# x and the weights of the first two panels packed k-tile by k-tile into one tensor for a gated-branch layer on eight cores

## The chip, the cores and the metric

The kernel runs on 8 cores of one Trainium2 chip, and all cores run the same program on their own slice of the tokens. The time is the device time of the slowest core, in microseconds. TensorE (PE) multiplies matrices, VectorE (DVE) and ScalarE (ACT) do elementwise work, GpSimd (POOL) a little of it, and SyncE (SP) issues most transfers. TensorE runs at one of two clock levels, 1.2 or 2.4 GHz; a granted clock of 0.50 in the profile is the lower one and 1.00 the higher one.

## What is computed

One layer of a hybrid encoder with four token-mixing branches, in fp32. The part of the reference that matters here (`D_MODEL` is 1024, the branches are 512 wide, 2048 prompt tokens and 64 sample tokens):

```
h = rmsnorm(x, g_pre[l])
proj = h @ w_in[l]
(a_u, a_v, a_z, b_a, b_b, b_z, c_x, c_z, d_b, d_c, d_x, d_z, gate_logits) = jnp.split(proj, SPLITS, axis=-1)
...
glu = b_a * jax.nn.sigmoid(b_b)
ext_b = jnp.concatenate([conv_states[l], glu], axis=1)
cb = causal_depthwise(ext_b, conv_b_w[l]) + conv_b_bias[l]
out_b = jax.nn.silu(layernorm(cb, ln_b_g[l], ln_b_b[l])) * jax.nn.silu(b_z)
...
y = merged @ w_out[l]
x = x + rmsnorm(y, g_post[l])
```

`causal_depthwise` is a convolution with 31 taps per channel.

## The kernel before, in words

**Tiling.** Each core has 264 own tokens (8 sample, 256 prompt) plus 60 halo tokens, 324 columns (`NB`). Everything lies transposed: channels on the 128 partitions, tokens along the free dimension. The contraction over 1024 channels is 8 k-tiles of 128. The work of TensorE is a list of 104 units (`UNITS`); most are panels, 128 output channels by all columns: for each k-tile three matmuls with fp32r operands (`w_hi` by `x_hi`, `w_hi` by `x_lo`, `w_lo` by `x_hi`), which together give fp32 accuracy. So a panel is 24 matmuls, and the split into high and low parts is made on the chip: ScalarE copies the weights rounded into `w_hi` (a read of `w_raw`), VectorE subtracts to get `w_lo`. The same is done with x: `xg_hi` is x times g_pre, rounded (ScalarE, `first_high`, L521), and `xg_lo` the rest (VectorE, `first_low`, L770). `w_raw`, `w_hi` and `w_lo` are rings of 7 slots, and `w_lo` lies on the place of `w_raw`.

**The start.** The first 8 units multiply x times g_pre without the norm's factor 1/rms, which is put on the results later. Meanwhile the squares of x are summed (ScalarE L525 and L553, VectorE L774, ending in `x_summed`), TensorE sums them over the channels by 16 small matmuls inside unit 3 (`all_squares`, L1040, `R_AT`), and after GpSimd's power and one spreading matmul in unit 4 VectorE makes the normed h for all later units.

**The order.** Each engine's program is written out by hand. SP issues x in five transfers (`load_x`, parts of 1, 1, 2, 2, 2 k-tiles, 1 + 324 elements a row, where the extra one is g_pre), then the weights of unit 2, the chunk tokens `xc`, unit 3, the columns `col`, units 4 to 8 and the constants. ScalarE's own queue brings the weights of units 0 and 1 in halves of 4 k-tiles (`load_half`, 256 KB each). Units 0 and 1 (`HALVED`) are done interleaved, in four blocks of two k-tiles: unit 0's 6 matmuls, then unit 1's 6. A block waits for the low part of its weight half (`half_lo_done`) and each k-tile for `xg_ready`. Before that `keep_clock(10)` (L1140) runs matmuls of ones on a spare bank while nothing has arrived, and `FILL` puts 2 and 1 more ahead of the second and third block. Each call of `keep_clock` shows as two matmuls a piece in the profile.

**The convolution.** From 117 to 260 us ScalarE makes the products of 30 taps (`tap_products`, L516: glu shifted, times the tap's weight per channel, into `tap`, two buffers of 4 by 256 elements), and VectorE adds each to the sum in PSUM (`conv_tap`, L732).

Of the kernel before, what the change touches and what calls it, by code (L numbers as in the profile page):

```python
# [198 lines left out]
X_PARTS = [(0, 1), (1, 2), (2, 4), (4, 6), (6, 8)]
X_PART = [n for n, (a, b) in enumerate(X_PARTS) for _ in range(a, b)]  # L200


def build(nc, x_t, xc_t, w_all, cols, bs_rows, lnv_rows, ws_t, pool_w, y_t, states_out, v_s):
# [11 lines left out]
    xa, xc = sb("xa", [P, KT, 1 + NB]), sb("xc", [P, KT, DEC])  # L215
    x = xa[:, :, 1:]
# [9 lines left out]
    w_lo = [sb(f"w_lo{s}", [P, DM], F32R, addr=ring_at + s * DM * 4) for s in range(SLOTS)]  # L226
    w_hi = [sb(f"w_hi{s}", [P, DM], F32R) for s in range(SLOTS)]
# [43 lines left out]
    tap = sb("tap", [P, 2, CT, PT])  # L271
# [25 lines left out]
    x_loaded = [sem(f"x_loaded{b}") for b in range(len(X_PARTS))]  # L297
# [3 lines left out]
    half_landed = [sem(f"half_landed{n}") for n in range(2 * HALVED)]  # L301
    half_hi_done, half_lo_done = sem("half_hi_done"), sem("half_lo_done")
# [64 lines left out]
    def _(sp):  # L367
        def load(u):

            if u >= SLOTS:  # L370
                sp.wait_ge(acc_done, UNIT_DONE[u - SLOTS])
            sp.dma_start(w_raw[u % SLOTS][:, :], w_all[u, :, :]).then_inc(w_landed[u % SLOTS], 16)

        def load_x(n):
            k = slice(*X_PARTS[n])
            sp.dma_start(xa[:, k, :], x_t[:, k, :]).then_inc(x_loaded[n], 16)

        for n in range(len(X_PARTS)):
            load_x(n)
# [95 lines left out]
    def _(act):  # L475
# [60 lines left out]
        load_half(1, 1)  # L536
        first_high(0)
        high_half(0, 0)
        first_high(1)
        high_half(1, 0)  # L540
        first_high(2)
        first_high(3)
        high_half(0, 1)
        first_high(4)
        first_high(5)
        high_half(1, 1)
        first_high(6)
        first_high(7)
# [84 lines left out]
    def _(dve):  # L633
# [134 lines left out]
        def first_low(k):  # L768
            dve.wait_ge(xg_hi_done, k + 1)
            dve.scalar_tensor_tensor(xg_lo[:, k, :], x[:, k, :], xa[:, k, 0:1], f(xg_hi)[:, k, :], ALU.mult,  # L770
                                     ALU.subtract).then_inc(xg_ready, 1)
# [538 lines left out]
```

## Time and profile before

| What | us |
|---|---|
| Median of 2 runs | 358.65 (351.7 to 365.6) |
| The profiled execution, slowest core | 351.65 |
| Its span on core 6, first to last instruction | 349.8 |
| Spans of the 8 cores | 347.6 to 349.8 |
| TensorE busy | 335.3 (96%) |
| VectorE busy | 275.8 (79%) |
| ScalarE busy | 208.8 (60%) |
| Chain that ended last, share of TensorE | 91% |

The profiled execution took 1.85 us more than its span. The share of the chain by engine says how much of the way back from the last instruction leads over that engine. In the 40 slices of the page TensorE is busy at nine tenths or more in all but the first two and the last, and its granted clock is below full in the second slice, from 8.7 to 17.5 us, and in the last:

```profile
PE   5899999999999999999999999999999999999990
...
DVE  1677989998876987769988998999998567887434
...
PEclk9699999999999999999999999999999999999996
```

### The profile page before, as it was taken

To read this page: it belongs to the slowest core of one execution; us is meant where nothing else is said; L and a number is where in the kernel's file an instruction comes from. 1 tells how busy PE (TensorE), PEld (TensorE's weight loads), DVE (VectorE), ACT (ScalarE), POOL (GpSimd) and SP (SyncE) were. 2 spreads that over 40 slices of the span, in tenths; PEclk is the share of its full clock that TensorE was granted. 3 is DMA by queue.
4 is the path that set the end of the run, shared out by engine and by line. 5 is a ranking of instruction groups with operands and counts; after the bars stand their busy time and mean duration, and the time that the engine had idled before them with its cause. 6 is when DMAs were issued, how large, how long until landed. Compare 5 with 4: busy or idle time off the path is not lost.

```text
span 349.8 us, 6759 instructions; the slowest of 8 cores (347.6 to 349.8 us)
## 1 busy us (share of the span) xinstructions
PE 335.3 (96%) x2586; PEld 329.2 (94%) x2586; DVE 275.8 (79%) x415; ACT 208.8 (60%) x359; POOL 52.6 (15%) x57
## 2 busy tenths in 40 slices
PE   5899999999999999999999999999999999999990
PEld 5899878999999999999999999999999999999990
DVE  1677989998876987769988998999998567887434
ACT  2774366354543888867668688888874647655100
POOL 0001522133341100000002100000000002473003
PEclk9699999999999999999999999999999999999996
DMA  6999533554444565555555565555554545553003
GB/s 120 346 307 245 204 120 121 182 179 137 166 153 148 183 196 181 181 183 178 181 176 178 171 210 188 177 173 186 184 180 155 190 154 182 180 182 120 2 0 125
DMA packets 18208, 59.66 MB, mean 171 GB/s; under 512 B 1984, under 2 KB 3392, under 8 KB 18176
## 3 DMA queue, kind: packets, MB, share of 16 engines
q1 hardware_dynamic: 17600, 58.19, 51.0%
q10 hardware_dynamic: 576, 1.05, 1.2%
q8 instruction: 20, 0.33, 0.4%
q14 instruction: 12, 0.10, 0.1%
HBM read 57.83 MB, written 1.40 MB: 169 GB/s over the span
## 4 chain that ended last, share of the span: by engine, by line
PE 91%; DVE 4%; DMA 2%; issue 0%; DVEq 0%; POOL 0%; ACT 0%; SPq 0%
PE acc L1086 83%; PE acc L1104 3%; DMA xa<-in_x_t 2%; DVE xs L820 1%; DVE w_lo L638 1%; PE acc L1067 1%; PE acc L1122 1%; PE acc L1118 1%; PE acc L1049 1%; PE acc L1140 0%; PE acc L1056 0%; DVE h_lo L826 0%; PE acc L1030 0%; PE acc L1040 0%; PE acc L1065 0%
## 5 line engine op out<-in xcount | busy, mean ns | idle before, releaser
L1086 PE MATMUL acc<-h_hi,w_hi 128*128 128x264 f32 (+2 forms) x544 | 155.9, 287 | 0.0
L1086 PE MATMUL acc<-h_hi,w_lo 128*128 128x264 f32 (+2 forms) x544 | 155.3, 285 | 0.0
L1086 PE MATMUL acc<-h_lo,w_hi 128*128 128x264 f32 (+2 forms) x544 | 155.2, 285 | 0.0
L638 DVE TENSOR_TENSOR w_lo<-w_raw,w_hi 128x1024 fp32r<-128x1024 f32 x102 | 128.2, 1263 | 12.5 <-ACT w_hi L482 3.9
L482 ACT ACTIVATE w_hi<-w_raw 128x1024 fp32r<-128x1024 f32 x102 | 107.1, 1054 | 29.2 <-DMA w_raw<-in_w_all 25.3
L1086 PEld LDWEIGHTS acc<-h_lo,w_hi 128*128 128x128 f32 x544 | 102.4, 188 | 0.1
L1086 PEld LDWEIGHTS acc<-h_hi,w_hi 128*128 128x128 f32 x544 | 102.3, 188 | 0.1
L1086 PEld LDWEIGHTS acc<-h_hi,w_lo 128*128 128x128 f32 x544 | 102.3, 188 | 0.0
L516 ACT ACTIVATE tap<-glu,col 128x256 f32<-128x256 f32 x120 | 51.0, 497 | 1.5 <-issue 0.4
L732 DVE TENSOR_TENSOR acc<-acc,tap 128x1024 f32<-128x1024 f32 x29 | 35.6, 1227 | 3.6 <-ACT tap L516 2.3
L1086 PE MATMUL acc<-out_hi,w_lo 128*128 128x264 f32 x128 | 36.3, 284 | 0.0
L1086 PE MATMUL acc<-out_hi,w_hi 128*128 128x264 f32 x128 | 36.2, 283 | 0.0
L1086 PE MATMUL acc<-out_lo,w_hi 128*128 128x264 f32 x128 | 36.1, 282 | 0.0
L426 POOL TENSOR_TENSOR out_lo<-res,out_hi 128x264 fp32r<-128x264 f32 x16 | 17.4, 1085 | 113.0 <-ACT out_hi L504 113.0
L1086 PE MATMUL acc<-xg_hi,w_hi 128*128 128x324 f32 x64 | 22.0, 344 | 4.2 <-DVE w_lo L644 2.5
L1086 PEld LDWEIGHTS acc<-out_hi,w_hi 128*128 128x128 f32 x128 | 24.1, 188 | 0.0
L1086 PEld LDWEIGHTS acc<-out_lo,w_hi 128*128 128x128 f32 x128 | 24.0, 188 | 0.0
L1086 PEld LDWEIGHTS acc<-out_hi,w_lo 128*128 128x128 f32 x128 | 24.0, 187 | 0.0
L412 POOL TENSOR_TENSOR r_col<-r_in,nhalf 88x3 f32<-88x3 f32 (+1 forms) x3 | 2.7, 905 | 126.0 <-DVEq L657 104.7
L1086 PE MATMUL acc<-xg_lo,w_hi 128*128 128x324 f32 x64 | 20.9, 326 | 0.0
L1086 PE MATMUL acc<-xg_hi,w_lo 128*128 128x324 f32 x64 | 20.7, 324 | 0.0
L493 ACT ACTIVATE sig<-acc,col 128x264 f32<-128x264 f32 x24 | 11.3, 471 | 12.9 <-PE acc L1086 12.8
(152 smaller groups left out, 411.8 us busy)
## 6 DMA issues: line engine op xcount, KB each, us to landing
w_raw<-in_w_all SPq DMA_DIRECT2D x102, 512.0 KB, 3.3
w_raw<-in_w_all ACTq DMA_DIRECT2D x4, 256.0 KB, 9.1
xa<-in_x_t SPq DMA_DIRECT2D x3, 325.0 KB, 10.4
out_y_t<-xa SPq DMA_DIRECT2D x3, 264.0 KB, 2.5
lnv<-in_lnv_rows SPq DMA_DIRECT2D x1, 512.0 KB, 11.0
col<-in_cols SPq DMA_DIRECT2D x1, 370.0 KB, 12.4
xa<-in_x_t SPq DMA_DIRECT2D x2, 162.5 KB, 6.9
bsx<-in_bs_rows SPq DMA_DIRECT2D x1, 272.0 KB, 9.7
```

What stands on the lines that cost most here:

```text
L426: pool.tensor_tensor(lo[:, c, :], src, f(hi)[:, c, :], ALU.subtract).then_inc(res_lo_done, 1)
L482: act.activation(w_hi[s][:, :], w_raw[s][:, :], ACT.Copy).then_inc(w_hi_done, 1)
L493: return act.activation(sig[:, SIG[key] % SIGS, 0:n], src, ACT.Sigmoid, bias=bias)
L516: ins = act.activation(tap[:, t % 2, c, :], glu[:, c, at:at + PT], ACT.Copy, scale=c1("conv_w", c * CK + t))
L638: dve.tensor_tensor(w_lo[s][:, :], w_raw[s][:, :], f(w_hi[s]), ALU.subtract).then_inc(w_lo_done, 1)
L732: dve.tensor_tensor(dst, conv_ps, tap[:, t % 2, :, :], ALU.add).then_inc(tap_used, 1)
L820: dve.scalar_tensor_tensor(xs[:, k, own], x[:, k, :], xa[:, k, 0:1], r_bc[:, own], ALU.mult, ALU.mult).then_inc(xs_ready, 1)
L1049: pe.matmul(bank(job, n), ones[0:m, :], diag[0:m, 0:n], start=True, stop=True).then_inc(side_done, 1)
L1067: ins = pe.matmul(out[:, ST + t * P:ST + (t + 1) * P], v_n[:, t, head], ws[:, c, :], start=True, stop=True)
L1086: ins = pe.matmul(bank(key, n), wt[s][:, wk], part[:, k, c0:c0 + n], start=(k == 0 and m == 0), stop=(k == nk - 1 and m == 2))
L1104: ins = pe.matmul(bank(key, WB), part[:, 2 * r + kk, cols_], wt[s][:, wk], start=(r == 0 and kk == 0 and m == 0), stop=(last and kk == 1 a ...
L1118: pe.matmul(bank(key, WB)[0:DEC, :], h_chunk[:, k, 0:DEC], w_lo[s][:, wk], start=False, stop=False)
```

## The change

The host packs x and the weights of units 0 and 1 into one tensor `first_t`. For each partition and k-tile it holds 581 elements: g_pre (1), x (324), 128 columns of unit 0's weights and 128 of unit 1's. SP brings it in the same five parts of k-tiles (`FIRST_PARTS`) as x came before, on one queue, into `xa`, which has rows of 581 instead of 325 elements. Per k-tile that is 290.5 KB instead of 162.5 KB; the bytes in all stay 2324 KB. ScalarE's queue has no transfer any more. `w_all` starts at unit 2.

For each part ScalarE now makes `xg_hi` of its k-tiles and then `w_hi` for both units at once; VectorE likewise `xg_lo`, then `w_lo` for both. TensorE has five blocks, one for each part, in place of four, and both units' matmuls of a block wait for the part's `first_lo_done`. `keep_clock` gets 11 instead of 10, and `FILL` puts 1 ahead of the second and of the third block.

The array `tap` has no place of its own: it is a view of the weight columns of `xa`, which are dead after the start, so its rows of 256 elements lie 581 apart.

The core of the diff:

```diff
-    xa, xc = sb("xa", [P, KT, 1 + NB]), sb("xc", [P, KT, DEC])
-    x = xa[:, :, 1:]
+    xa = sb("xa", [P, KT, 1 + NB + HALVED * P])
+    x, w_first = xa[:, :, 1:1 + NB], xa[:, :, 1 + NB:]
+    xc = sb("xc", [P, KT, DEC])
...
-    tap = sb("tap", [P, 2, CT, PT])
+    tap = w_first.rearrange("p (b c) t -> p b c t", c=CT)
...
+    def raw_of_both(a, b):
+        return w_first[:, a:b, :].rearrange("p k (u m) -> p u k m", m=P)
+
+    def tiles_of_both(ring, a, b):
+        return ring[:, 0:HALVED, a * P:b * P].rearrange("p u (k m) -> p u k m", m=P)
...
-        for n in range(len(X_PARTS)):
-            load_x(n)
+        for n, part_ in enumerate(FIRST_PARTS):
+            k = slice(*part_)
+            sp.dma_start(xa[:, k, :], first_t[:, k, :]).then_inc(first_landed[n], 16)
...
+        def first_high(n):
+            a, b = FIRST_PARTS[n]
+            act.wait_ge(first_landed[n], 16)
+            for k in range(a, b):
+                act.activation(xg_hi[:, k, :], x[:, k, :], ACT.Copy, scale=xa[:, k, 0:1]).then_inc(xg_hi_done, 1)
+            act.activation(tiles_of_both(w_his, a, b), raw_of_both(a, b), ACT.Copy).then_inc(first_hi_done, 1)
...
-        load_half(0, 0)
-        load_half(1, 0)
-        load_half(0, 1)
...
-        FILL = {2: 2, 4: 1}
+        FILL = {1: 1, 2: 1}
         pe.wait_ge(consts_set, 1)
-        keep_clock(10)
-        for k in range(0, KT, 2):
-            keep_clock(FILL.get(k, 0))
+        keep_clock(11)
+        for n, part_ in enumerate(FIRST_PARTS):
+            keep_clock(FILL.get(n, 0))
             for u in range(HALVED):
-                pe.wait_ge(half_lo_done, 2 * (k // CT) + u + 1)
-                panel(UNITS[u], u, 0, KT, xg_hi, xg_lo, 0, NB, lambda kk: pe.wait_ge(xg_ready, kk + 1), range(k, k + 2))
+                pe.wait_ge(first_lo_done, n + 1)
+                panel(UNITS[u], u, 0, KT, xg_hi, xg_lo, 0, NB, lambda kk: pe.wait_ge(xg_ready, kk + 1), range(*part_))
```

On ScalarE the program begins before as follows, up to unit 2's weights (`w_raw_55`, `w_raw_56` and `w_hi_69`, `w_hi_70` are the slots of units 0 and 1):

```order
L529 DMA w_raw_55<-in_w_all 128x512
L529 DMA w_raw_56<-in_w_all 128x512
...
L529 DMA w_raw_56<-in_w_all 128x512
L521 ACTIVATE xg_hi<-xa 128x324
L487 ACTIVATE w_hi_69<-w_raw_55 128x512
L521 ACTIVATE xg_hi<-xa 128x324
L487 ACTIVATE w_hi_70<-w_raw_56 128x512
L521 ACTIVATE xg_hi<-xa 128x324 x2
L487 ACTIVATE w_hi_69<-w_raw_55 128x512
```

And after the change:

```order
L523 ACTIVATE xg_hi<-xa 128x324
L524 ACTIVATE w_hi<-xa 128x2x128
L523 ACTIVATE xg_hi<-xa 128x324
L524 ACTIVATE w_hi<-xa 128x2x128
L523 ACTIVATE xg_hi<-xa 128x324 x2
L524 ACTIVATE w_hi<-xa 128x2x256
```

The four transfers are gone, and four weight copies of 512 elements have become two of 256 and three of 512. VectorE's subtractions follow the same order.

On TensorE the start before is this; the ones are `keep_clock`, `w_hi_69` is unit 0 and `w_hi_70` unit 1:

```order
L1140 MATMUL acc<-ones 128x128 x10
L1086 MATMUL acc<-xg_hi,w_hi_69 128x324
L1086 MATMUL acc<-xg_lo,w_hi_69 128x324
...
L1086 MATMUL acc<-xg_lo,w_hi_70 128x324
L1086 MATMUL acc<-xg_hi,w_lo_63 128x324
L1140 MATMUL acc<-ones 128x128 x2
```

And after the change, where the ring has one name and the units can't be told by it:

```order
L1114 MATMUL acc<-ones 128x128 x11
L1060 MATMUL acc<-xg_hi,w_hi 128x324
...
L1060 MATMUL acc<-xg_hi,w_lo 128x324
L1114 MATMUL acc<-ones 128x128
L1060 MATMUL acc<-xg_hi,w_hi 128x324
```

Before, 12 matmuls of two k-tiles stand between the first ones and the next; after the change 6 matmuls of one k-tile stand there, then 6 of the next, and only then the blocks of 12.

## Rows read from the trace of the kernel before

**Rows 1.** The cores' view: span from first to last instruction, and mean granted clock

```profile
core 3: 347.6 us, clock 0.990
...
core 6: 349.8 us, clock 0.982
```

**Rows 2.** Timeline, TensorE: start, duration, the 16 token-square matmuls; core 3, then core 6

```profile
22.65 1.45 PE L1040 MATMUL acc<-ones_dm,x_sq 128*97 128x1 f32 x16
...
24.81 1.45 PE L1040 MATMUL acc<-ones_dm,x_sq 128*97 128x1 f32 x16
```

**Rows 3.** Windows, core 6: busy time of each engine, granted clock, DMA share, GB/s

```profile
10.00:12.00 2.00, 1.65 (x6) 1.65 (x7) 1.35 (x3) 1.23 (x4) 0.00 (x0) 0.50 1.00 386
12.00:14.00 2.00, 2.00 (x10) 2.00 (x9) 2.00 (x5) 1.97 (x5) 0.00 (x0) 0.50 1.04 373
...
117.00:262.00 145.00, 145.00 (x1192) 145.00 (x1191) 127.84 (x168) 112.64 (x205) 5.38 (x11) 1.00 0.56 183
```

**Rows 4.** Timeline, ScalarE, core 6: start, duration; in brackets idle time ahead, its releaser

```profile
6.61 0.56 ACT L521 ACTIVATE xg_hi<-xa 128x324 fp32r<-128x324 f32 x1 [2.97 <-DMA xa<-in_x_t]
...
9.15 0.56 ACT L521 ACTIVATE xg_hi<-xa 128x324 fp32r<-128x324 f32 x1 [1.46 <-DMA xa<-in_x_t]
...
11.01 1.02 ACT L521 ACTIVATE xg_hi<-xa 128x324 fp32r<-128x324 f32 x2 [0.77 <-DMA xa<-in_x_t]
...
12.57 1.02 ACT L521 ACTIVATE xg_hi<-xa 128x324 fp32r<-128x324 f32 x2
...
16.11 1.06 ACT L482 ACTIVATE w_hi<-w_raw 128x1024 fp32r<-128x1024 f32 x1 [1.09 <-DMA w_raw<-in_w_all]
```

**Rows 5.** Groups by line and form, 0 to 30 us: busy, mean ns, idle

```profile
L482 ACT ACTIVATE w_hi<-w_raw 128x1024 fp32r<-128x1024 f32 x7 | 7.3, 1055 | 3.6 <-DMA w_raw<-in_w_all 3.6
...
L638 DVE TENSOR_TENSOR w_lo<-w_raw,w_hi 128x1024 fp32r<-128x1024 f32 x4 | 4.9, 1222 | 1.6 <-ACT w_hi L482 1.4
...
L644 DVE TENSOR_TENSOR w_lo<-w_raw,w_hi 128x512 fp32r<-128x512 f32 x4 | 2.8, 692 | 0.0
...
L487 ACT ACTIVATE w_hi<-w_raw 128x512 fp32r<-128x512 f32 x4 | 2.5, 614 | 0.0
...
L774 DVE TENSOR_TENSOR x_sq<-x_sq 128x648 f32<-128x648 f32 x3 | 2.5, 833 | 0.4 <-ACT x_sq L525 0.3
```

**Rows 6.** Timeline, VectorE, core 6

```profile
12.58 0.69 DVE L644 TENSOR_TENSOR w_lo<-w_raw,w_hi 128x512 fp32r<-128x512 f32 x1
...
17.20 1.23 DVE L638 TENSOR_TENSOR w_lo<-w_raw,w_hi 128x1024 fp32r<-128x1024 f32 x1 [1.43 <-ACT w_hi L482]
...
21.22 1.22 DVE L638 TENSOR_TENSOR w_lo<-w_raw,w_hi 128x1024 fp32r<-128x1024 f32 x1
...
22.36 0.79 DVE L774 TENSOR_TENSOR x_sq<-x_sq 128x256 f32<-128x256 f32 x2
```

**Rows 7.** Timeline, TensorE, core 6, first two panels

```profile
8.47 0.42 PE L1086 MATMUL acc<-xg_hi,w_hi 128*128 128x324 f32 x1 [2.52 <-DVE w_lo L644]
...
10.36 0.64 PE L1086 MATMUL acc<-xg_hi,w_hi 128*128 128x324 f32 x1 [1.17 <-DVE xg_lo L770]
10.79 0.47 PE L1086 MATMUL acc<-xg_lo,w_hi 128*128 128x324 f32 x1
...
12.68 0.47 PE L1086 MATMUL acc<-xg_hi,w_lo 128*128 128x324 f32 x1
...
15.97 0.34 PE L1086 MATMUL acc<-xg_hi,w_lo 128*128 128x324 f32 x1
```

**Rows 8.** Timeline, TensorE, core 2, first two panels

```profile
9.05 0.64 PE L1086 MATMUL acc<-xg_hi,w_hi 128*128 128x324 f32 x1 [3.34 <-DVE w_lo L644]
...
15.53 0.31 PE L1086 MATMUL acc<-xg_lo,w_hi 128*128 128x324 f32 x1
```

**Rows 9.** Chain of waits, core 6: start, duration, what

```profile
16.98 7.99 PE acc L1086 x54
```

**Rows 10.** Tile view of tap: duration min/median/max ns, first and last start

```profile
L732 DVE TENSOR_TENSOR acc<-acc,tap x29: 1223/1225/1233, 120.1 to 253.6; 128x1024 f32<-128x1024 f32 x29
```

More of the change, by code:

```diff
@@ L195 @@
 NSTATES = _o
+assert CT * 2 == KT and HALVED * P == PT
 Y_PARTS = [(0, 2), (2, 4), (4, 5), (5, 7), (7, 8)]
@@ L225, in build @@
     w_raw = [sb(f"w_raw{s}", [P, DM]) for s in range(SLOTS)]
-    w_lo = [sb(f"w_lo{s}", [P, DM], F32R, addr=ring_at + s * DM * 4) for s in range(SLOTS)]
-    w_hi = [sb(f"w_hi{s}", [P, DM], F32R) for s in range(SLOTS)]
+    w_los, w_his = sb("w_lo", [P, SLOTS, DM], F32R, addr=ring_at), sb("w_hi", [P, SLOTS, DM], F32R)
+    w_lo, w_hi = ([ring[:, s, :] for s in range(SLOTS)] for ring in (w_los, w_his))
     late_at = at[0]
@@ L296, in build @@
     sem = nc.alloc_semaphore
-    x_loaded = [sem(f"x_loaded{b}") for b in range(len(X_PARTS))]
+    first_landed = [sem(f"first_landed{n}") for n in range(len(FIRST_PARTS))]
     x_chunk_loaded = sem("x_chunk_loaded")
@@ L300, in build @@
     w_landed = [sem(f"w_landed{s}") for s in range(SLOTS)]
-    half_landed = [sem(f"half_landed{n}") for n in range(2 * HALVED)]
-    half_hi_done, half_lo_done = sem("half_hi_done"), sem("half_lo_done")
+    first_hi_done, first_lo_done = sem("first_hi_done"), sem("first_lo_done")
     w_hi_done, w_lo_done = sem("w_hi_done"), sem("w_lo_done")
@@ L525, in square @@
             act.activation(x_sq[:, k, 0:NB], x[:, k, :], ACT.Square).then_inc(squared, 1)
-        def load_half(u, half):
-            n = slice(half * WB, (half + 1) * WB)
-            act.dma_start(w_raw[u][:, n], w_all[u, :, n]).then_inc(half_landed[2 * u + half], 16)
-        load_half(0, 0)
-        load_half(1, 0)
-        load_half(0, 1)
         act.wait_ge(consts_set, 1)
         act.activation(sig[:, 0, 0:1], ones[:, 0:1], ACT.Sigmoid)
[L536 to L548, printed above, removed]
+        for n in range(len(FIRST_PARTS)):
+            first_high(n)
         high(2)
@@ L767, in _, with first_low @@
         dve.drain().then_inc(consts_set, 1)
[L768 to L771, printed above, removed]
+        def first_low(n):
+            a, b = FIRST_PARTS[n]
+            for k in range(a, b):
+                dve.wait_ge(xg_hi_done, k + 1)
+                dve.scalar_tensor_tensor(xg_lo[:, k, :], x[:, k, :], xa[:, k, 0:1], f(xg_hi)[:, k, :], ALU.mult,
+                                         ALU.subtract).then_inc(xg_ready, 1)
+            dve.wait_ge(first_hi_done, n + 1)
+            dve.tensor_tensor(tiles_of_both(w_los, a, b), raw_of_both(a, b), f(tiles_of_both(w_his, a, b)),
+                              ALU.subtract).then_inc(first_lo_done, 1)
         def add_squares(to, other, n, c):
@@ L776, in _ @@
         own, chunk = slice(0, NB), slice(NB, NH)
-        first_low(0)
-        low_half(0, 0)
-        first_low(1)
-        low_half(1, 0)
-        first_low(2)
-        first_low(3)
-        low_half(0, 1)
-        first_low(4)
-        first_low(5)
-        low_half(1, 1)
-        first_low(6)
-        first_low(7)
+        for n in range(len(FIRST_PARTS)):
+            first_low(n)
         low(2)
@@ L1251 @@
     shared = {
-        "w_all": np.stack([panel(*x) for x in UNITS]),
+        "w_all": np.stack([panel(*x) for x in UNITS[HALVED:]]),
         "lnv_rows": np.stack([np.asarray(ln_v_g)[0], np.asarray(ln_v_b)[0]]),
@@ L1256 @@
     }
+    w_first = np.stack([panel(*x).reshape(P, KT, P) for x in UNITS[:HALVED]], axis=2).reshape(P, KT, HALVED * P)
     def rows(a, lo, hi):
```

26 lines of the change are left out of this document (6 added, 20 removed).

## The prediction

> **What bounds the kernel now.** I read the cores' view first, then TensorE's timeline of the first 30 us, then what ScalarE and VectorE waited for there, and last a few windows. The spans of the cores differ by 2.2 us: core 3 needs 347.6 us, core 6 349.8 us [rows 1]. The token squares of unit 3 start at 22.65 us on core 3 and at 24.81 us on core 6 [rows 2]. Subtracted from the spans that is 324.95 and 324.99 us. So everything behind the token squares takes the same time on both, and the whole difference lies ahead of them. In the convolution's stretch TensorE is busy for 145.00 of 145.00 us [rows 3], so there is nothing to gain there by faster helpers. The time of a core is therefore the start of the token squares (call it T, 24.81 us on the slowest core) plus 325.0 us, and the device time is 1.85 us more than the slowest span (351.65 against 349.8). The reader should see in these rows that the change can only act through T, as long as the engines behind it keep up.
>
> What sets T on core 6? TensorE's first real matmul starts at 8.47 us, and from 10.36 us on it runs without a wait [rows 7]. ScalarE waits for x at 6.61, 9.15 and 11.01 us, and for unit 2's weights at 16.11 us [rows 4]. The matmuls from 10.36 us run at the lower clock: 0.27 us apart, seven steps from 10.79 to 12.68 us, with a granted clock of 0.50 [rows 3, 7]. From 15.97 us on they are fast, and 54 of them take 7.99 us, 0.148 us each [rows 9]. So 5.6 us of low clock lie on the path. Core 2 had 6.5 us of it, from 9.05 to 15.53 us [rows 8].
>
> **When the packed parts land.** The bytes are the same, 2324 KB. The two queues of before share the transfer engines, so I count both. When x's first part was there (6.61 us) some 418 KB had come, the first weight half with it; at 9.15 us two of each, 837 KB; at 11.01 us with the third x part and the third half about 1418 KB. The parts are now 290, 290, 581, 581 and 581 KB, in sum 290, 581, 1162, 1743 and 2324. Between the points: the first lands at 6.61 - 128/418 x 2.54 = 5.8 us, the second at 7.6 us, the third at 9.15 + 325/581 x 1.86 = 10.2 us. Beyond 1418 KB I go by the rate, 386 and 373 GB/s or 377 and 364 KB a us [rows 3]: 11.9 and 13.5 us. Unit 2's weights have the same bytes ahead of them and stay at 16.1 us.
>
> Here is a rule that would speak for a change of rate: does one queue carry less than two? ScalarE's four weight copies had no idle time ahead of them [rows 5], so the second queue kept up with x's: both were served alike. The Trainium skill (DMA: Bandwidth & Descriptors, section Issuing engines are not separate DMA queues) says that transfers from different issuers run on the same 16 engines and interleave, so that a second issuer saves issue time only. By that rule this part of the change costs nothing; no run here shows it yet.
>
> **From landing to matmul.** Before, x at 6.61 us led to a matmul at 8.47 us, 1.86 us. Now the weight tile has 256 elements, not 512. The slopes are (1055 - 614)/512 on ScalarE and (1222 - 692)/512 on VectorE [rows 5], so 256 elements less save 0.22 and 0.27 us: 1.37 us. For a part of two k-tiles the row from 11.01 us (ScalarE starts) to 12.58 + 0.69 us (the weights' low part is done) gives 2.3 us [rows 4, 6], with the same 512 elements as the new form. ScalarE spends 12.57 - 11.01 = 1.56 us on such a part. Ready times for core 6: 7.2, 9.0, 12.5, 14.2 and 15.8 us; ScalarE is free for the last part at 13.45 us, just as it lands. The four transfers taken off ScalarE's queue lay in its idle time before x and save nothing.
>
> **What TensorE does with it.** The first block (6 matmuls) runs at 7.2 us, 1.3 us earlier than before, the second at 9.0 us. At either clock it is through them, with the one keep_clock, by 10.0 to 11.0 us. The third block comes at 12.5 us. That is a new gap of 1.5 to 2.5 us where TensorE worked without a break before. Behind it are 36 matmuls.
>
> At the low clock from 12.5 us for core 6's 5.6 us: 5.6/0.27 = 20.7 matmuls, the other 15.3 at 0.148 take 2.3 us, end 20.4 us. Units 2 and 3 up to the token squares are 30 matmuls, 4.4 us. T = 24.8 us, against 24.81: no change, **351.6 us**. With core 2's 6.5 us it is 24.1 and 11.9 matmuls, T = 25.2 us, 352.0 us. So the work brought forward (12 matmuls begun 1.3 us earlier) is given back by the wait for a part twice as large and by a low clock that begins its count later.
>
> **The tap products** lie 581 elements apart instead of 256. VectorE's adds take 1223 to 1233 ns for 1024 elements [rows 10], 36 us in all. For a price of gaps I have x_sq, rows of 324 taken at a time: 833 ns for 648 elements, and the line through the two w_lo forms gives 692 + 136/512 x 530 = 833 ns [rows 5]. None of these has a gap between rows, so a price is open: from 0 to what VectorE has free. In the stretch it is idle for 145.0 - 127.8 = 17.2 us over 30 adds, 0.57 us each [rows 3]. Below that it is hidden behind TensorE. I take 0, by the nearest row.
>
> **The rivals.**
>
> *The clock stays high through the gap.* The first matmul at 8.47 us took 0.42 us, the one at 10.36 us behind the next wait 0.64 us [rows 7]: the clock was still high at the former. If the second block and keep_clock are enough to hold the level, the blocks run at 12.5, 14.3 and 16.1 us and end at 17.9 us. Then other waits take over: unit 2's low weights are done at 17.20 + 1.23 = 18.43 us, unit 3's at 22.44 us, the squares' sum at 22.36 + 0.79 = 23.15 us [rows 6]. Unit 3 starts at 22.5 us and its 6 matmuls end at 23.4 us. T = 23.4 us, 1.4 us less: 350.2 us. For it speaks the earlier start, against it that core 6 idled 2.5 us ahead of 8.47 us and 1.17 us more and was at 0.50 after that.
> The Trainium skill (TensorE: Matmul & The Clock Gate, What's actually happening) says that the gate gives the full rate after sustained work and takes it back when the engine was idle. By that the new gap counts against the change; the fall between 8.47 and 10.36 us agrees.
>
> *The parts come no earlier.* If the third part lands at 11.01 us, where x's third did, everything moves by 0.8 us, and with 6.5 us of low clock T is 26.0 us: 352.9 us, slower by 0.3%.
>
> *One queue is slower alone.* If it moves only what x's queue moved (325 KB by 9.15 us, 650 KB by 11.01 us), the third part lands near 12.5 us: 2.3 us more, 353.9 us. Against it: such a queue would have the engines to itself.
>
> *The taps cost more.* Should a gap between rows double an add, VectorE has 30 x 1.2 = 36 us more and 17.2 us free; TensorE waits for the rest, 19 us: 370 us. It decides from 0.57 us an add. No row points to it.
>
> **How the numbers follow.** Forecast, low clock through the third block (351.0 to 352.3 us): 0.52. Clock stays high, 350.2 us: 0.25. Parts no earlier, 352.9 us: 0.12. One queue slower, 353.9 us: 0.08. Taps: 0.03. The first four are all within 2%, which is 7 us and about what a measurement of this kernel can tell from no change. So same has 0.96, slower 0.03, and faster 0.01 for what I haven't seen: T would have to fall by 7 us to about 18 us, before unit 2's weights are split at 18.43 us. By the profiled execution alone the range would be 349.8 to 354.0 us. My sum stands on 351.65 us, though, while the median of the two runs shown is 358.65 us, from 351.7 and 365.6 us. A median may lie there again whatever the change does, so the range goes up to 358.7 us.
>
> **What would show it.** The first block's first matmul near 7.2 us and the second's near 9.0 us on the slowest core; a TensorE wait for VectorE's w_lo of 1.5 us or more ahead of the third block; matmuls 0.27 us apart behind it; T within 0.5 us of 24.8 us; spans less T again 325.0 us; tap adds at 1225 ns. I am wrong if TensorE shows no such gap, if the third part lands after 11.1 us, if unit 2 waits for its weights (then the clock held), or if the adds grow by more than 0.57 us.

## The result, and the profile after

| | before | after |
|---|---|---|
| Median of the runs shown together | 351.6 (351.06 to 366.13, 12 runs) | 350.21 (349.25 to 351.01, 13 runs) |
| Profiled execution | 351.65 | 349.91 |
| Slowest span | 349.8, core 6 | 348.1, core 2 |
| TensorE busy | 335.3 | 333.9 (96%) |
| VectorE busy | 275.8 | 277.2 (80%) |
| ScalarE busy | 208.8 | 210.7 (61%) |

The ratio is 0.9959, with a 95% interval of 0.9945 to 0.9973: about 1.4 us faster, inside the 2% of "same". Single executions far above the rest (366.13 us here, eight of twelve in the last experiment) show some cores at a lower granted clock than the rest, and are left out of every ratio.

Of the page's 40 slices, the rows that were shown of before:

```profile
PE   8699999999999999999999999999999999999990
...
DVE  2779999988977987778988999999887558797534
...
PEclk9999999999999999999999999999999999999997
```

The second slice of TensorE's granted clock was 6 and is now 9 on the slowest core. The cores' view after the change, to be held against [rows 1]: the slowest core is now core 2.

```profile
core 2: 348.1 us, clock 0.994
...
core 6: 346.1 us, clock 0.992
```

TensorE's timeline on core 2, where [rows 2, 7, 8] showed other cores before (start, duration, in brackets the idle time ahead):

```profile
6.04 0.39 PE L1060 MATMUL acc<-xg_hi,w_hi 128*128 128x324 f32 x1
...
7.16 0.40 PE L1060 MATMUL acc<-xg_hi,w_hi 128*128 128x324 f32 x1
...
10.97 0.41 PE L1060 MATMUL acc<-xg_hi,w_hi 128*128 128x324 f32 x1 [2.45 <-DVE w_lo L754]
...
13.74 0.42 PE L1060 MATMUL acc<-xg_hi,w_hi 128*128 128x324 f32 x1 [0.72 <-DVE w_lo L754]
...
15.67 0.41 PE L1060 MATMUL acc<-xg_hi,w_hi 128*128 128x324 f32 x1
...
21.26 0.42 PE L1060 MATMUL acc<-xg_hi,w_hi 128*128 128x324 f32 x1
...
22.24 1.45 PE L1014 MATMUL acc<-ones_dm,x_sq 128*97 128x1 f32 x16
```

The first block starts at 6.04 us and the second at 7.16 us. Then comes the forecast gap: 2.45 us of idle time ahead of the third block. Its matmuls are 0.15 us apart, so the clock stays high here. The token squares start at T = 22.24 us. Span less T is 348.1 - 22.24 = 325.86 us.

Core 0 is one of the two cores (0 and 1) that still fall to the lower level, after a gap of 2.36 us:

```profile
10.77 0.41 PE L1060 MATMUL acc<-xg_hi,w_hi 128*128 128x324 f32 x1 [2.36 <-DVE w_lo L754]
...
11.79 0.47 PE L1060 MATMUL acc<-xg_hi,w_hi 128*128 128x324 f32 x1
...
14.76 0.47 PE L1060 MATMUL acc<-xg_hi,w_lo 128*128 128x324 f32 x1
15.03 0.36 PE L1060 MATMUL acc<-xg_hi,w_hi 128*128 128x324 f32 x1
```

From 11.79 to 15.03 us the steps are 0.27 us: 12 matmuls, 3.24 us, where core 6 before had 5.6 us [rows 7].

ScalarE on core 2 shows when the parts were there, against [rows 4]:

```profile
4.02 0.56 ACT L523 ACTIVATE xg_hi<-xa 128x324 fp32r<-128x324 f32 x1 [1.78 <-DMA xa<-in_first_t]
...
5.27 0.56 ACT L523 ACTIVATE xg_hi<-xa 128x324 fp32r<-128x324 f32 x1 [0.38 <-DMA xa<-in_first_t]
...
8.65 1.02 ACT L523 ACTIVATE xg_hi<-xa 128x324 fp32r<-128x324 f32 x2 [2.52 <-DMA xa<-in_first_t]
...
11.41 1.02 ACT L523 ACTIVATE xg_hi<-xa 128x324 fp32r<-128x324 f32 x2 [1.22 <-DMA xa<-in_first_t]
...
13.34 1.02 ACT L523 ACTIVATE xg_hi<-xa 128x324 fp32r<-128x324 f32 x2 [0.38 <-DMA xa<-in_first_t]
...
14.86 1.06 ACT L487 ACTIVATE w_hi<-w_raw 128x1024 fp32r<-128x1024 f32 x1
```

And VectorE on core 2, against [rows 6]:

```profile
5.09 0.42 DVE L754 TENSOR_TENSOR w_lo<-xa,w_hi 128x256 fp32r<-128x256 f32 x1
...
10.23 0.69 DVE L754 TENSOR_TENSOR w_lo<-xa,w_hi 128x512 fp32r<-128x512 f32 x1
...
15.95 1.23 DVE L623 TENSOR_TENSOR w_lo<-w_raw,w_hi 128x1024 fp32r<-128x1024 f32 x1 [0.34 <-ACT w_hi L487]
...
19.99 1.22 DVE L623 TENSOR_TENSOR w_lo<-w_raw,w_hi 128x1024 fp32r<-128x1024 f32 x1
21.12 0.79 DVE L758 TENSOR_TENSOR x_sq<-x_sq 128x256 f32<-128x256 f32 x2
```

The tap view, against [rows 10]: the adds from rows 581 elements apart take what they took before.

```profile
L711 DVE TENSOR_TENSOR acc<-acc,xa x29: 1223/1226/1233, 117.5 to 251.0; 128x1024 f32<-128x1024 f32 x29
```

The transfers tell where the time came from. The windows of core 6 before, in a stretch ahead of that of [rows 3] (the last three numbers are the granted clock, the busy share of the transfer engines and GB/s):

```profile
2.00:4.00 2.00, 2.00 (x11) 2.00 (x11) 0.00 (x0) 1.49 (x2) 0.00 (x0) 1.00 0.79 135
4.00:6.00 2.00, 1.95 (x10) 1.70 (x8) 0.00 (x0) 0.00 (x0) 0.00 (x0) 1.00 0.85 110
6.00:8.00 2.00, 0.00 (x0) 0.00 (x0) 0.79 (x2) 1.08 (x2) 0.00 (x0) 1.00 0.95 180
```

The same core after:

```profile
2.00:4.00 2.00, 2.00 (x11) 2.00 (x11) 0.00 (x0) 0.50 (x3) 0.00 (x0) 1.00 0.94 278
4.00:6.00 2.00, 2.00 (x11) 2.00 (x11) 1.16 (x3) 1.46 (x4) 0.00 (x0) 1.00 1.02 203
6.00:8.00 2.00, 2.00 (x16) 2.00 (x15) 0.62 (x2) 0.00 (x1) 0.00 (x0) 1.00 0.95 263
```

135, 110 and 180 GB/s have become 278, 203 and 263. The engines were hardly less busy before (0.79 and 0.85 against 0.94 and 1.02). Share by rate, each byte held an engine 1.7 times as long in the first window (0.79/135 against 0.94/278) and 1.5 times in the second. The packed rows are also longer, though; halves_contiguous below compares rows of equal length. From 2 to 8 us core 6 moved 850 KB before, 1488 KB after. A table over all 8 cores, worked out from these windows and TensorE's timelines (the kernels with names are the experiments below; KB are 1000 bytes):

| Kernel | KB, 2 to 8 us: mean (lowest, highest core) | T: mean (lowest, highest) | Ratio to before |
|---|---|---|---|
| before | 1044 (850, 1254) | 23.58 (22.65, 24.81) | 1 |
| after | 1406 (1312, 1488) | 21.92 (21.52, 22.44) | 0.9959 |
| halves_contiguous | 1344 (1310, 1372) | 21.93 (21.39, 22.90) | 0.9962 |
| halves_own_tensor | 1253 (1124, 1492) | 22.61 (21.27, 23.24) | 0.9991 |
| before_one_queue | 939 (850, 1016) | 23.61 (22.55, 24.36) | 0.9992 |
| two_queues | 1244 (1160, 1300) | 23.50 (22.90, 24.05) | 0.9984 |
| split_one_queue | 1177 (1110, 1258) | 23.27 (23.12, 23.59) | 0.998 |

From 2 to 14 us before and after move the same, 3.25 and 3.24 MB on the mean core. The change doesn't bring more bytes by 14 us. It brings them earlier and more evenly: the core that got least before got 850 KB, the one that gets least now 1312 KB. The bytes of the first 8 us don't settle T by themselves: two_queues moved 1244 KB by then and before 1044, at the same mean T.

### The profile page after: what moved, and what is told of

Its sections match the earlier page's. It is cut to its first block, busy times and chain, and to the rows that moved or that the text cites. A ratio compares the mean times of both kernels' runs of the same rounds, so it can differ in the third digit from the quotient of the medians.

```text
span 348.1 us, 6759 instructions; the slowest of 8 cores (346.1 to 348.1 us)
## 1 busy us (share of the span) xinstructions
PE 333.9 (96%) x2586; PEld 326.9 (94%) x2586; DVE 277.2 (80%) x416; ACT 210.7 (61%) x360; POOL 51.5 (15%) x57
## 4 chain that ended last, share of the span: by engine, by line
PE 84%; DVE 5%; DMA 4%; DVEq 2%; POOL 1%; issue 1%; ACT 1%; SPq 0%
PE acc L1060 76%; PE acc L1078 3%; DMA xa<-in_first_t 3%; DVEq L918 2%; DMA w_raw<-in_w_all 1%; DVE xs L794 1%; DVE w_lo L623 1%; POOL mg_lo L431 1%; PE acc L1041 1%; DVE merged L920 1%; PE acc L1096 1%; PE acc L1092 1%; PE acc L1023 1%; POOL out_lo L431 0%; PE acc L1030 0%
## 5 line engine op out<-in xcount | busy, mean ns | idle before, releaser
L516 ACT ACTIVATE xa<-glu,col 128x256 f32<-128x256 f32 x120 | 51.0, 497 | 1.3
L711 DVE TENSOR_TENSOR acc<-acc,xa 128x1024 f32<-128x1024 f32 x29 | 35.6, 1227 | 3.7 <-ACT xa L516 2.6
L1060 PE MATMUL acc<-xg_hi,w_hi 128*128 128x324 f32 x64 | 21.1, 330 | 3.7 <-DVE w_lo L754 3.2
L1060 PE MATMUL acc<-xg_lo,w_hi 128*128 128x324 f32 x64 | 19.9, 311 | 0.0
L1060 PE MATMUL acc<-xg_hi,w_lo 128*128 128x324 f32 x64 | 19.9, 310 | 0.0
L1060 PE MATMUL acc<-mg_hi,w_hi 128*128 128x264 f32 x64 | 18.4, 287 | 0.1
## 6 DMA issues: line engine op xcount, KB each, us to landing
xa<-in_first_t SPq DMA_DIRECT2D x2, 290.5 KB, 3.7
```

Source lines behind the costliest of these rows:

```text
L516: ins = act.activation(tap[:, t % 2, c, :], glu[:, c, at:at + PT], ACT.Copy, scale=c1("conv_w", c * CK + t))
L711: dve.tensor_tensor(dst, conv_ps, tap[:, t % 2, :, :], ALU.add).then_inc(tap_used, 1)
L1060: ins = pe.matmul(bank(key, n), wt[s][:, wk], part[:, k, c0:c0 + n], start=(k == 0 and m == 0), stop=(k == nk - 1 and m == 2))
```

## What the slow early transfers hung on

I had two ideas for the faster start. One was the number of queues. The other was the form of the rows: before, a weight half was 2048 bytes a partition out of rows of 4096 bytes, so that the rows read lay 4096 bytes apart, with as much unread between them. The packed rows are longer, 2324 bytes in a part of one k-tile and 4648 in a part of two. They are a slice too: `first_t` keeps all eight k-tiles of a partition together, so they lie 18592 bytes apart.

**two_queues**: the packed tensor stays, x's columns come on SP's queue and the weights' on ScalarE's.

```diff
-            sp.dma_start(xa[:, k, :], first_t[:, k, :]).then_inc(first_landed[n], 16)
+            sp.dma_start(xa[:, k, 0:1 + NB], first_t[:, k, 0:1 + NB]).then_inc(first_landed[n], 16)
...
+            act.dma_start(xa[:, k, 1 + NB:], first_t[:, k, 1 + NB:]).then_inc(first_w_landed[n], 16)
```

> The changed kernel, but the weight columns of each part come on ScalarE's queue and x's on SyncE's, so there are two queues again with rows of 1300 and 1024 bytes a k-tile; blocks and sums as in the changed kernel. Theory A (what counts is how few bytes stand ahead of the first part, and a second queue costs nothing): x's first part and the weights' first part both by 4.6 us on every core, second by 6.0 us, token squares at 22.4 us, 350.2 us. Theory B (transfers of the first 6 us are paid by the packet, so small packets bring fewer bytes): first part after 5.5 us, second after 7.5 us, about 150 GB/s instead of 250 between 2 and 4 us. If the time then stays at 350.2 us, the early parts don't set the end; if they do, 351.5 us.

Measured: 351.45 us, ratio 0.9984 (0.9968 to 1.0).

**split_one_queue**: the same ten transfers, all on SP's queue.

```diff
+            sp.dma_start(xa[:, k, 0:1 + NB], first_t[:, k, 0:1 + NB]).then_inc(first_landed[n], 16)
+            sp.dma_start(xa[:, k, 1 + NB:], first_t[:, k, 1 + NB:]).then_inc(first_w_landed[n], 16)
```

> The changed kernel with each part as two transfers on the same queue, x's columns and then the weights' (rows of 1300 and 1024 bytes a k-tile). It has the small packets of e1_two_queues but one queue. Theory A: first part by 4.6 us, second by 6.0 us, 350.2 us. Theory B: first part after 5.5 us, second after 7.5 us, as with two queues. A third theory, C (two queues share the engines badly): as fast as the changed kernel here, slow in e1_two_queues.

Measured: 351.24 us, 0.998 (0.9962 to 0.9997). The two hardly differ in time, so the second queue is not what costs. Both stand above the packed version (0.9959) in their middle values, with overlapping intervals. Their rows have 1300 and 1024 bytes a k-tile in place of 2324 or 4648. From 2 to 4 us two_queues has 203 to 262 GB/s and split_one_queue 159 to 181, so the rate there doesn't decide between them. What both lack comes later: 2.93 and 2.90 MB on the mean core from 2 to 14 us, where after has 3.24, and unit 2's weights are copied at 16.11 and 15.88 us on the mean core, where after does it at 14.43.

**before_one_queue**: the kernel before, its four weight halves issued by SP between x's parts.

```diff
-            act.dma_start(w_raw[u][:, n], w_all[u, :, n]).then_inc(half_landed[2 * u + half], 16)
+            sp.dma_start(w_raw[u][:, n], w_all[u, :, n]).then_inc(half_landed[2 * u + half], 16)
```

> The kernel before with the four weight halves moved from ScalarE's queue to SyncE's, each behind the x part of its number; nothing is packed. Theory A (bytes ahead): the first x part lands by 4.0 us, the first half's 256 KB behind it by 5.5 us, the second block's data by about 8 us; token squares 1 us earlier than before, 350.8 us. Theory C (two queues share badly): as A. Theory B (packets): no change in the rate up to 6 us, first matmul near 8 us on the slow cores, 351.6 us.

Measured: 351.85 us, 0.9992 (0.9974 to 1.001): no change. x's first part is there sooner (ScalarE takes it at 3.67 us on the mean core, before at 5.58), but the transfers from 2 to 8 us are as slow as before, and T stays. In device time one queue in place of two is free, and gains nothing. That is what the Trainium skill's rule says (DMA: Bandwidth & Descriptors, section Issuing engines are not separate DMA queues), and these three runs agree with it.

**halves_contiguous**: the kernel before with both queues and all its transfers. Only the host's layout of units 0 and 1 is another: each half is stored as one block, so that its 2048-byte rows lie back to back.

```diff
+            src = w_all[u, half * P // 2:(half + 1) * P // 2, :].rearrange("q (t c) -> (q t) c", c=WB)
-            act.dma_start(w_raw[u][:, n], w_all[u, :, n]).then_inc(half_landed[2 * u + half], 16)
+            act.dma_start(w_raw[u][:, n], src).then_inc(half_landed[2 * u + half], 16)
...
+    half_major = lambda a: np.concatenate([a[:, h * WB:(h + 1) * WB].reshape(P // 2, 2 * WB) for h in range(2)])
...
-        "w_all": np.stack([panel(*x) for x in UNITS]),
+        "w_all": np.stack([half_major(panel(*x)) if u < HALVED else panel(*x) for u, x in enumerate(UNITS)]),
```

> The kernel before, two queues, but in w_all the weights of units 0 and 1 are stored half by half, so that the 128 rows of 2048 bytes of a transfer lie one behind the other and not 4096 bytes apart. Pitch theory (what was slow in the first 8 us is reading half rows at a pitch of 4096 bytes): 200 to 280 GB/s between 2 and 4 us on every core instead of 105 to 229, first matmul by 7.0 us everywhere, T at most 23.6 us, 350.8 us. Own-tensor theory (slow is the first touch of the large tensor): no change, T up to 24.8 us, 351.7 us.

Measured: 350.4 us, 0.9962 (0.9945 to 0.9979), as much as the whole change. Core 6 of this run:

```profile
2.00:4.00 2.00, 2.00 (x11) 2.00 (x11) 0.00 (x0) 1.49 (x2) 0.00 (x0) 1.00 0.75 233
4.00:6.00 2.00, 1.34 (x10) 1.15 (x8) 1.00 (x2) 1.09 (x2) 0.00 (x0) 1.00 1.01 191
6.00:8.00 2.00, 0.71 (x3) 0.45 (x3) 0.46 (x2) 0.85 (x2) 0.00 (x0) 0.98 0.99 249
```

233, 191 and 249 GB/s, where the same transfers with rows 4096 bytes apart ran at 135, 110 and 180. The rows are as long as before, and share by rate says that a byte held an engine 1.8, 1.5 and 1.3 times as long before in the three windows. Core 6 had been the worst off; summed over all eight cores the rates went from 1292, 1126 and 1759 to 1829, 1571 and 1974 GB/s. x's own transfers gained with the weights', though their rows are the same in both kernels: from 2 to 4 us core 6 moved 0.13 MB of them for 46.7% of the engines' time before, and 0.20 MB for 40.0% now.

So the packing with x, the five blocks and the one queue aren't needed for the gain: the layout of the weight rows alone gives it. The changed kernel reads no half rows either, and its mean T is the same (21.92 and 21.93 us). That its own gain comes this way is the nearest reading; no run keeps its packing and brings the slow rows back.

**halves_own_tensor**: the halves come from a tensor of their own, still with rows 4096 bytes apart.

```diff
-            act.dma_start(w_raw[u][:, n], w_all[u, :, n]).then_inc(half_landed[2 * u + half], 16)
+            act.dma_start(w_raw[u][:, n], w_two[u, :, n]).then_inc(half_landed[2 * u + half], 16)
```

> The kernel before, two queues, with the weights of units 0 and 1 in a tensor of their own of 1 MB, the halves still 2048 bytes of rows 4096 bytes apart. Pitch theory: no change, T up to 24.8 us, 351.7 us. Own-tensor theory: 200 to 280 GB/s between 2 and 4 us on every core, first matmul by 7.0 us, T at most 23.6 us, 350.8 us.

Measured: 351.03 us, 0.9991 (0.9973 to 1.0008). No change of the time can be told from this, but it isn't nothing in the trace. From 2 to 4 us every core reaches 225 to 260 GB/s; then some collapse, as core 3:

```profile
2.00:4.00 2.00, 2.00 (x11) 2.00 (x11) 0.00 (x0) 1.49 (x2) 0.00 (x0) 1.00 0.93 260
4.00:6.00 2.00, 1.27 (x11) 1.08 (x9) 1.21 (x2) 1.08 (x2) 0.00 (x0) 1.00 0.98 82
6.00:8.00 2.00, 0.71 (x3) 0.44 (x3) 0.00 (x0) 0.52 (x2) 0.00 (x0) 0.94 0.90 243
```

The mean T comes down by about 1 us (23.58 to 22.61). By the signs set down above this run fits the own-tensor theory at the start: 225 to 260 GB/s on every core, the first matmul at 6.81 us at the latest, T at most 23.24 us. The time doesn't follow: the slowest core, core 3, has a T of 23.23 us and loses 1.1 us behind it (span less T is 326.07 us). So where a tensor lies has a part in it that I can't explain, and the distance of the rows is not the whole cause of a late T. Of the two edits only the contiguous halves show in the time, 350.4 against 351.03 us side by side, and even there the intervals just touch. Nor is a gap between rows slow in itself: the packed rows lie 18592 bytes apart and ran at 234 to 278 GB/s from 2 to 4 us. What makes the half rows slow, their distance of 4096 bytes or something else about them, stays open, as no run has another distance.

## What limits T now

**all_single**: eight parts of one k-tile in place of 1, 1, 2, 2, 2.

```diff
-FIRST_PARTS = [(0, 1), (1, 2), (2, 4), (4, 6), (6, 8)]
+FIRST_PARTS = [(k, k + 1) for k in range(KT)]
```

> The changed kernel with eight parts of one k-tile in place of five, so eight blocks of six matmuls. If the end of the first two panels is set by the last part's landing and the chain behind it (2.3 us for two k-tiles, 1.4 us for one, then 12 or 6 matmuls), the panels end 1.5 us earlier (about 16.0 us), but the token squares only move until the sum of the squares is there, about 0.3 us: 349.9 to 350.2 us. If packets of 2324 instead of 4648 bytes slow the later parts, the last part lands 1 us later and the gain is gone: 350.5 us or more.

Measured: 0.996 (0.9943 to 0.9978), as after. The 48 matmuls of the first two units are over earlier: the last one starts at 15.69 us on the mean core, not at 17.10. T doesn't follow, with a mean of 22.68 us. TensorE now waits on every core for the low part of unit 2's weights, the next limit that the prediction named. On the cores with the latest T, 4 and 7 (24.11 and 23.84 us), their copy starts at 15.65 and 15.37 us, and the wait is longest:

```profile
18.02 0.64 PE L1060 MATMUL acc<-xg_hi,w_hi 128*128 128x324 f32 x1 [1.82 <-DVE w_lo L623]
18.46 0.47 PE L1060 MATMUL acc<-xg_lo,w_hi 128*128 128x324 f32 x1
```

After idle times of 1.82 and 2.04 us these two cores run at the lower clock until 21.4 and 21.7 us, while the other six, idle for 0.9 to 1.6 us, keep the higher one. From 18.02 us core 4 takes 6.09 us for the 30 matmuls up to T, which would be 4.4 us at the higher clock. The sum of the squares is done at 22.70 us there and holds nothing up. So here the clock cost 1.6 us of T, behind the wait for the weights.

**fill_gap**: 14 `keep_clock` matmuls ahead of the third block instead of 1, so that the gap isn't idle.

```diff
-        FILL = {1: 1, 2: 1}
+        FILL = {1: 1, 2: 14}
```

> The changed kernel with 14 keep_clocks instead of 1 ahead of the third block, 2.0 us at the high clock, into a gap that was 1.9 to 3.0 us long. If it is the idle gap that takes the clock down on some cores (cores 0 and 1 of the changed kernel had 12 to 14 matmuls 0.27 us apart behind it), no core has such a stretch now, the first two panels end 0.5 to 1 us earlier there, and T (the start of the token squares) is at most 22.2 us on every core: 349.9 to 350.2 us. If the low stretch comes from something else, it is still on two or three cores and the time is 350.2 us or, with the gap overfilled, 350.5 us.

Measured: 350.36 us, 0.9962 (0.9949 to 0.9976), the same as after. On core 4 the gap is filled and the third block runs fast:

```profile
8.45 3.29 PE L1114 MATMUL acc<-ones 128*128 128x128 f32 x28
11.49 0.40 PE L1060 MATMUL acc<-xg_hi,w_hi 128*128 128x324 f32 x1
11.73 0.31 PE L1060 MATMUL acc<-xg_lo,w_hi 128*128 128x324 f32 x1
```

On all eight cores the granted clock is now 1.00 in every window from 8 to 16 us, where cores 0 and 1 had 0.50 from 12 to 14 us after the change. Yet nothing is gained: T is 21.76 to 23.38 us, latest on core 7, where the copy of unit 2's weights starts only at 15.97 us, and on five cores span less T is 325.6 to 326.2 us. In the profiled execution of after the low clock lay on cores 0 and 1, which were not the slowest. In six of the fourteen executions of after whose cores are on record, though, the slowest core has a mean clock as low as theirs (0.986 to 0.989). So what fill_gap shows is that holding the clock there brings nothing that can be told from noise, not that the low stretch costs nothing in every execution.

**early_squares**: on top of the change, ScalarE squares k-tiles 0 to 3 in its idle time behind the second and third part, and VectorE adds them there.

```diff
             first_high(n)
+            if n in (1, 2):
+                square_pair(2 * n - 2)
         high(2)
-        square(0)
         square(1)
```

> The changed kernel with the squares of k-tiles 0 to 3 made on ScalarE behind the second and third part, where it waits for the next transfer, and their first sum on VectorE behind the third part, instead of behind unit 2's weights. In the changed kernel T was 0 to 0.5 us later than the 48th matmul plus 4.58 us (before: 4.58 us on every core), because the sum of the squares and unit 3's low weights came last. Theory: T is again the 48th matmul plus 4.6 us on nearly every core, 0.2 to 0.5 us earlier on the slow ones: 349.9 us. Rival (downstream waits take it back, as they took 0.9 us of the change): T earlier, span less T later by as much, 350.2 us.

Measured: 349.98 us (6 runs), 0.993 (0.9907 to 0.9952). The squares' sum on core 0 now starts at 19.43 us, where core 2 after had 21.12:

```profile
19.43 0.79 DVE L762 TENSOR_TENSOR x_sq<-x_sq 128x256 f32<-128x256 f32 x2
```

Behind the first two units TensorE then goes on without a wait on nearly every core. It is the best version, though its lead over after is 0.2 us in the medians, and its mean T is the same 21.92 us. The two intervals overlap (0.9907 to 0.9952, 0.9945 to 0.9973), and they come from different batches.

## Where part of T's gain goes back

The latest T fell from 24.81 us (core 6) to 22.44 us (core 1), 2.4 us, and that of the slowest core to 22.24 us (core 2), 2.6 us. The profiled execution became 1.7 us shorter and the median 1.4 us. The rest is no longer 325.0 us on every core of after; on cores 1, 2, 5 and 7 it is longer:

| Core | 0 | 1 | 2 | 3 | 4 | 5 | 6 | 7 |
|---|---|---|---|---|---|---|---|---|
| T | 22.16 | 22.44 | 22.24 | 22.20 | 21.57 | 21.62 | 21.52 | 21.58 |
| Span less T | 324.94 | 325.36 | 325.86 | 324.70 | 324.63 | 325.58 | 324.58 | 325.52 |

Before, it was 324.93 to 325.08 us on all eight. Core 2's chain of waits shows where the rest is lost:

```profile
293.93 4.63 DMA w_raw<-in_w_all
...
298.58 1.06 ACT w_hi L487
299.64 0.32 ACT out_hi L504
...
300.03 1.48 POOL out_lo L431
...
301.55 2.11 PE acc L1060 x15
```

A weight transfer that takes 4.63 us sets the chain: the weight copy at 298.58 us comes late, `out_hi` stands behind it in ScalarE's order, GpSimd makes `out_lo` from that, and TensorE waits. It is one wait, found on cores 2, 5 and 7 and on none before; core 1's chain has a late transfer too (4.33 us from 305.84 us), ahead of the high part of the merged result (view of what waited for what, TensorE, 60 to 335 us, core 2):

```profile
PE acc L1060 <- POOL out_lo L431: 0.7, 1, 0.7
```

Why is the transfer late? Core 2 and core 3, tile view of `w_raw` from 285 to 303 us, the line on landing of each:

```profile
DMA to landing us min/median/max: 4.2/4.6/4.9
```

```profile
DMA to landing us min/median/max: 3.2/3.3/4.2
```

4.6 us on one core, 3.3 on the other, with T's 0.04 us apart. I went through all profiled executions by pairs of cores (0 and 1, 2 and 3, 4 and 5, 6 and 7), before and after included, split_first and ahead_4_3 (below) left out because there the rest is long on every core, 44 pairs. Where the two T's lie within 0.3 us, a core of the pair has lost time behind T (over 325.35 us) in 14 of 15 pairs. At 0.3 to 0.7 us it is 6 of 13, above 0.7 us 3 of 16. Of the cores whose median landing from 285 to 303 us was over 4.0 us 20 of 21 lost time, of the others 6 of 67. So it looks as if two neighbours that run in step disturb each other's weight stream, and as if a change that evens out the start puts them in step. This is a correlation; no run set the two cores of a pair apart on purpose, since both run one program.

**hold_1us**: after, with 7 more `keep_clock` matmuls ahead of unit 2 on every core.

```diff
+        keep_clock(7)
         for u, (name, ph, i) in enumerate(UNITS):
```

> The changed kernel with 7 more keep_clocks between the first two panels and unit 2, 1.0 us at the high clock. If T is set by the matmuls, T moves by 1.0 us; if the squares' sum and unit 3's weights had it already, by 0.5 to 1.0 us. If span less T is a constant the time grows by as much, to 351.0 us. If the cores that run early lose time later to late weights whatever they do (span less T falls back from 325.9 to 325.0 us when T is late), the time grows by less than half: 350.2 to 350.6 us.

Measured: 351.34 us, 0.9977 (0.996 to 0.9994). The mean T is 23.36 us, and the rest is 324.64 to 324.94 us on seven cores. The eighth, core 7, has the same wait and 325.71 us. The time goes up by 0.6 us by the ratios (1.1 us by the medians) for 1.4 us of mean T. The intervals of the two ratios overlap, so the size is not sure. It fits that T still counts and that a part of it is met by a rest that is short again.

**split_first**: ScalarE makes `out_hi` behind the unit "BZ" before the weight copy, so that a late transfer can't hold it.

```diff
+            if u and UNITS[u - 1][0] == "BZ":
+                for item in SPLITS[u - 1]:
+                    split_high(item)
             if READY <= u + HI_AHEAD < NU:
                 high(u + HI_AHEAD)
```

> The changed kernel with one order changed on ScalarE: behind a BZ unit the high part of its result (out_hi) is made before, and not after, the high part of the weights five units ahead. In the changed kernel three cores (2, 5 and 7) lost 0.6 to 0.7 us near 300 us, where TensorE waited for GpSimd's out_lo behind ScalarE's out_hi behind a weight copy whose transfer landed late. Theory: with the order changed no core waits there, span less T is 324.6 to 325.2 us on all cores instead of up to 325.9, 349.6 us. Rival (the loss lies elsewhere too): span less T still reaches 325.6 us on some cores, 350.2 us.

Measured: 351.06 us, 0.9988 (0.9975 to 1.0): worse than after. Now the wait for `out_lo` is there on all eight cores, 0.9 us each:

```profile
PE acc L1063 <- POOL out_lo L431: 0.9, 1, 0.9
```

The rest grew to 325.78 to 327.06 us. My theory that the order on ScalarE alone makes this wait has fallen.

**ahead_4_3**: weights are split 4 and 3 units ahead instead of 5 and 4.

```diff
-HI_AHEAD, LO_AHEAD = 5, 4
+HI_AHEAD, LO_AHEAD = 4, 3
```

> The changed kernel with the weight copies made 4 and the low parts 3 units ahead, in place of 5 and 4, so that a transfer of weights may land one unit (about 3 us) later before ScalarE's queue stands still for it. Theory (the 0.6 to 0.9 us lost behind the token squares is ScalarE standing in front of a late weight transfer with out_hi behind it): no TensorE wait for out_lo near 300 us, span less T at most 325.2 us on all cores, 349.4 us. Rival: the shorter lead makes new waits for w_lo or for VectorE's results behind the weight copy, span less T 325.5 us or more everywhere, 350.5 us or more.

Measured: 0.9984 (0.9955 to 1.0014) from four executions, 350.75 to 352.36 us, with a rest of 326.11 to 326.66 us on every core. The wait for `out_lo` is gone on all eight, and new ones are there, above all 0.7 us for `w_lo` that ends between 46 and 48 us on every core, which none of after's has. On every core of this trace less lead costs more than it saves; by the ratios it can't be told from after. How to get the 0.9 us back stays open.

## Where the prediction was right, and where wrong

The forecast was 351.6 us by a T that stays, 351.0 to 352.3 us with its bounds. 350.21 us came, the number of the rival with the high clock. On the slowest core of the two profiles T is 2.6 us lower and the rest 0.9 us longer. Step by step:

- **Landings of the parts: wrong.** This is the step that failed: "the bytes are the same", and points read off the slowest core. Predicted were 5.8, 7.6, 10.2, 11.9 and 13.5 us. Core 2 has 4.02, 5.27, 8.65, 11.41 and 13.34, and the other cores' first parts came at 3.7 to 4.4 us. The late parts are nearly right and the early ones 1.6 to 2.3 us too late. Bytes were not the measure of the first 8 us: the half rows 4096 bytes apart held the engines of core 6 1.8, 1.5 and 1.3 times as long for a byte as the same halves stored as blocks, where halves_contiguous changes only that. The count was low as well. In units of 1000 bytes it has 428 KB by 6.61 us, and the windows of core 6 give 601, since the transfers behind the landed ones were under way.
- **"Unit 2's weights stay at 16.1 us": wrong for the core that mattered.** On the mean core it held: their copy starts at 14.50 us before and 14.43 us after. But 16.11 us was core 6's own, the latest of eight (13.38 to 16.11). After, the eight lie between 14.16 and 14.86 us. I took the slowest core's lag for a property of the kernel; with the early transfers evened out it was gone, so it reads as a share that this core lost to the others.
- **From landing to matmul: nearly right.** A part of one k-tile was put at 1.37 us; core 2 takes from 4.02 to 5.09 + 0.42 = 5.51 us, 1.49. A part of two was put at 2.3 us; from 8.65 to 10.97 us it is 2.32. The first block then didn't even wait for data on most cores: it started at 6.04 us, when the matmuls of ones were over.
- **The gap ahead of the third block: nearly right**, 1.5 to 2.5 us forecast, 1.42 to 2.49 us of idle time measured over the eight cores.
- **The low clock through the third block: wrong on six of eight cores.** Cores 0 and 1 had it for about 3.2 us instead of 5.6. That was the choice between forecast and rival, and the rival with the high clock (350.2 us, 0.25) is what happened on these six. The rule on the clock gate that I had cited (the Trainium skill, TensorE: Matmul & The Clock Gate, What's actually happening) spoke against the change: an idle engine loses the rate. Two cores agree with it, after 2.36 and 2.25 us of idle time; cores 2 and 3 kept the rate after 2.45 and 2.49 us. Fill_gap, with the high clock on all eight, is no faster.
- **T: 24.8 us forecast, 22.24 us measured on the slowest core, 22.44 us the latest.** The rival's T was 23.4 us. Its three limits came 1.2 us earlier, all by the same step: unit 2's weights 14.86 instead of 16.11 us, its low part done at 15.95 + 1.23 = 17.18 instead of 18.43, unit 3's at 21.21 instead of 22.44, the squares' sum at 21.91 instead of 23.15. So the rival had the clock right on six cores, and 1.25 us of late weights was its mis-sized term. Its wait in unit 3 for the low weights is there (the first matmul at 21.26 us, the weights done at 21.21), but it is small: the last of the 48 matmuls starts at 17.41 us and T follows 4.83 us later, where every core before had 4.58. T stands mostly on the landings of the later parts and the matmuls behind them.
- **325.0 us behind T: nearly right on cores 0, 3, 4 and 6 (324.6 to 324.9), wrong on the slowest.** I had said that all behind T is constant as long as the engines keep up. On core 2 they don't, by 0.9 us. That the rival gave 350.2 us and 350.21 us came is thus partly luck: T was 1.2 us lower than the rival's on core 2, and the rest 0.9 us longer.
- **One queue, and the taps: right.** One queue costs nothing (before_one_queue), and the adds take 1223 to 1233 ns at both distances. The taps with a place of their own were not run on the chip; the equal rows suffice for that.
- **"Parts no earlier" and "one queue slower alone": both fell**, as the third part landed at 8.15 to 8.72 us on all cores. The second one's 12.5 us was also too early by its own terms: the 512 KB missing at 11.01 us were taken at the rate of both queues together. At the 175 KB a us of x's queue they would have landed near 13.9 us.

## What to carry to other kernels

When the first microseconds count, read GB/s and the transfer engines' busy share of every core in windows of 2 us, and look at how the rows of each transfer lie in memory. A slice out of longer rows can be worth storing as a block of its own: that one edit on the host did here what the rebuilt start did. It isn't every slice, as the packed rows are one too and came fast; so test it by the rate. The lag of the slowest core isn't a constant: ask whether it is its own or a share that it loses to the others. And an offset between an early event and the end that is constant over all cores before need not stay so after a change at the start.

## What I had not expected of the hardware

- Rows of 2048 bytes read 4096 bytes apart ran at 105 to 229 GB/s from 2 to 4 us, with eight cores at once; the same rows back to back at 204 to 254, and rows of 2324 and 4648 bytes, 18592 bytes apart, at 234 to 278.
- From 10 to 12 us it is the other way round. Before moved 386 to 406 GB/s there on all eight cores, after 270 to 346. By 14 us both have moved the same bytes. I have no explanation for the high rate of before.
- Idle times of 2.36 and 2.25 us were followed by the lower clock on cores 0 and 1; 2.45 and 2.49 us on cores 2 and 3 were not, with the same program and the same work ahead. In all_single 1.82 and 2.04 us were followed by it on cores 4 and 7, and 0.9 to 1.6 us on the other six were not.
- Two neighbouring cores in step: one lands its 512 KB weight transfers in 3.3 us, the other in 4.6. Why is not shown.
